# Hybrid layer on 8 cores: loads of tile 1 wait for the key chunk of w_in, three value steps first, new step orders

## The diff under test

SyncE's wait before the first load of tile 1 (and so before all that follows in its list, the gate bias too) is for the key chunk of w_in, where it was for the last value row block. PE takes three value steps of tile 0 ahead of its key steps, where it took one, so they are merged into one run. All five lists of steps are new; they hold the same steps in another order.

```diff
--- before.py
+++ after.py
@@ -79,38 +79,38 @@
 G0 = first_groups()
 
 PE_ORDER = (
-    "bbabbdcchchihccihhichcidhidiodoieopfefelkgpgekclphrbbfrigjdgoobdobplfkcchcjrhkppolcirohhicopfpoodoidfpphikglcieo"
...
+    "bbabbdddcchchichihcchihicihdoiefiefoekolpggekclpfhprbbrigdoojgbdlopbfckchcjrhkoppilcrhhooicfdppidofipopkohglcieo"
...
 ACT_ORDER = (
-    "aaaaaacbbbbbbbccmcdmegdmegdhifjfdhjbikeaafcgfmmcimeabhbjbghjibkmmbmmegccaeghmfimbjdfmmahfjbkmiefadmbgmmehjidmdma"
...
+    "aaaaccbcbbabbbbamcdegdmegdhmifjfdhbjiekaafcmgfmciaembhjbbghijmbkmbegmccmegahmfimbjdfmafhjmbkmeifamdbgmmehijdmmda"
...
 DVE_ORDER = (
-    "bcbcbbccaddddfgfgfbhgifhfghggfjjhfigihibhcchlmnlolumnokkjlufppgujwddqwhbbrksccokddqrufgfsbfowgjjpcuhfwggphqqrrsf"
...
+    "bbjccbabdccdddfgfgfhfgghfghbjfgihfgbhchlcmhnoljliimnokkpuliufugwddwhqrbkbsccokddpqrfsgfjbujfopwgjhpucfwgghqqrsfr"
...
 POOL_ORDER = (
-    "aaaafbcbecbcbbcbccabcadddghhbcgfgaaddgbachhbcbcddbgcbacdegbcghaghbcdagbdchgdbcbchdabcggdbbaccbcdbcbcgdadghgadghd"
...
+    "aaaaebcbcbbccbcbcafbcadhdgdghbcgaadbcadhbchfbcgdbgcdbcgdgabhcaghbcdadbcedaggbhcbcdghbcgbdbccbcdabgcbcdaggdahgdhd"
...
 SP_ORDER = (
-    "afaaaaeccccababccceacdebfdebacadcccbeabdeacbbdacdceceadccdbbceccaedceccadeabcbcdebccadcabeababccddeeccadebccccde"
...
+    "aafcaeaacccabecbcadcabedcbaecdcabcdfcebaaebdbccceacbcdaceccdedbaeadbccccecbdaecddecabecaabcbdacebdeccbccdcacdefc"
...
 
 
 def rows():
@@ -944,7 +944,7 @@
         for st in sp_plan:
             k, n, i = st
             if k == "xd":
-                w.wait_ge(ld_v[7], 0)
+                w.wait_ge(ld_wi[3], 0)
                 w.wait_ge(d_hn, (0, i) if n == 1 and i < 3 else (n, i - 1) if n > 1 and i else (1, 0) if n == 1 else (n - 1, 3))
                 load_x(n, i)
             elif k == "ht":
```

More of the change, by code:

```diff
@@ L92 @@
-ACT_ORDER = (
-    "aaaaaacbbbbbbbccmcdmegdmegdhifjfdhjbikeaafcgfmmcimeabhbjbghjibkmmbmmegccaeghmfimbjdfmmahfjbkmiefadmbgmmehjidmdma"
[L94 to L98, removed]
@@ L99 @@
-DVE_ORDER = (
-    "bcbcbbccaddddfgfgfbhgifhfghggfjjhfigihibhcchlmnlolumnokkjlufppgujwddqwhbbrksccokddqrufgfsbfowgjjpcuhfwggphqqrrsf"
[L101 to L106, removed]
+    "bbabbdddcchchichihcchihicihdoiefiefoekolpggekclpfhprbbrigdoojgbdlopbfckchcjrhkoppilcrhhooicfdppidofipopkohglcieo"
@@ new lines @@
+    "ohqppgiqgkpcqqhooflgppieqcqoopjqhfooklepipecooppjchdphlookpcpoiqhioopccdphiohpcfhpoopdipdioocpchpoiopkhogpieiopf"
+    "oompepqooppqpngoopqoolppqpokplgoopfooppegeopcooppjchcppoohkiflpoopmddpjioophqlnoopcpcpkqpooihqpphooqcooppicphoop"
+    "fpoohpdpoopifooppcpoohpiikpoopdlioolppgpmoopqpoopqpnqkoopgpoopgpoopeooppeoopqppqoopqfpoopgooppqpjoopmkpoeooppelo"
+    "oppfpoopjpopolnopqpoopcopophkpoopgooppigoogpgpepoopcooppfpchoopcpoohphloppofpipkooqpoopcpkooilqqphfpocpoohpjoppq"
+    "kooplifpicidoophejdcidhdkeoplepicqdpoohqcciqhoopfdophpcpiqkoopcpdhhoopigiflppcieoohqckqoidhqqplfpigoopegjoogppcl"
@@ new lines @@
+    "fpoohqkjeipeooppqdklpocchppooqpqooiphccipoochpdoophphficicoophpfihpoopckpoohplieidooikplpdmpgqnpfgoojgpoopqoogpe"
+    "qplpepooeppooqpoodpcpoohmpfpookcnqipcoophcppdoohjipchooppkqoohipplqpoopqoopipcdhpoopfpooicppfoophcpoophlipioopgk"
+    "iooppemppdkoolqnpoopqpooqpepooppopoopfoppjopomlpoopqooppeookppgpoopqpoopfpoopnjoopqppooppkoopqpopooppoqopelpopoo"
+    "pgpoopopoppooppoopgpopooppooppopoopqooppqpopooppoopopqppqqqqq")
+ACT_ORDER = (
+    "aaaaccbcbbabbbbamcdegdmegdhmifjfdhbjiekaafcmgfmciaembhjbbghijmbkmbegmccmegahmfimbjdfmafhjmbkmeifamdbgmmehijdmmda"
+    "bmmgbcihmjbmmmkbbcmmbegmacmcmmbbmhmfmdmjegammdmmlfmmaimmmhjfmimekdmfmdmabgmbmbmhmeijmcmcgmmilbmmbhjmmkmmbmmbamme"
+    "gmmcmmegmmbmmhmmcimmifmmammljmmfmmhmfmadmmjmdmkmmmmfemmagmmmdhmmdimmemmgmmimlmjmbmmmmhfjmmfkfmmdfmmabmemgmmbbmmi"
+    "mmegmmhjmmbhajimkmmbemmgmhmjiembacmdgcbcmchdmijdabkcmbbmmaegcmbmmmbhcmmjfeigbdabmhjckmimeammfdfgfmbmiaehmgmddmjm"
+    "cihmjbbmmkmbmbammbcmmegbbmmegmmbhimjdmchmijmcfkleafmmfmmgamfdmimmdmdmmmbcmmehjblmmbmbmcmgmbmmhjmmimmkmbmmcmegmmb"
+    "emgmbmmimmfhmmjdchmmijmlmkmmdmmmmmemgmmmmmmidmmhmmjfmmemmlmgmmmmmhjmmmmkmmmmdimmmmmmmmffmmmmmmmmmmmmmmmm")
@@ new lines @@
+DVE_ORDER = (
+    "bbjccbabdccdddfgfgfhfgghfghbjfgihfgbhchlcmhnoljliimnokkpuliufugwddwhqrbkbsccokddpqrfsgfjbujfopwgjhpucfwgghqqrsfr"
+    "musnhohjmgunkbhfogcliivhkuvbkcfvgvpqjkrhpblcufvsveogvqelrhublsifogcfugipjfhgviuhffqgghprfsugqhrmhbinojfgfhgcukhl"
+    "hstbuclvvkumnobvjvcukjpieiqeplrklsufqogfrfghbjtsuicghovffvguhvpvgpfhqirfugqbscmjgnrshoiumfgnhihojhutkbvpvucvklkb"
+    "uvlpcqvvrsqrukvbotjsleuloevufgchpkjkuqikklrpjsqrfmbnogffujsgpgcmhnvofhbvujvqgcrfpqsgovhhhfbirjugsclhfgoepeluplhb"
+    "jifuivgcuvqfhfrsvgumgubnofhquvfjgrghuskhchfmnlgovfbjvhupcigvqvpqhbrkclkusrkofuegvsbhoplejiulvfjpgcufvvghqrfhfsgu"
+    "fbiggqrhmfhfugnsghoimfgnhohulihcptkvijuqbckrksvibiocklupveellqjjuvfgtfvhgfursfipgohgfuvghpvvhuigfjqrsqrmsfhignuo"
+    "fgmnhjhokhiultpvuqvprvlsujotvqluvrksuvpovuvuqrlupqksrksvuvvuvvvvv")
@@ L107 @@
 POOL_ORDER = (
-    "aaaafbcbecbcbbcbccabcadddghhbcgfgaaddgbachhbcbcddbgcbacdegbcghaghbcdagbdchgdbcbchdabcggdbbaccbcdbcbcgdadghgadghd"
-    "gbgcbhdcabgcdhbcbcdbgabcdgcbcdggdaghhdgadddggbhchadgadbcbcgbghdhbaccbcdabcgdgdbcdhghabcddggbcgdbcgadbcdbcgbchgah"
-    "bgcdadbcggdhgadhbcgbcdbcbcdbcbbcdacgbchhdggagdadgbgdcbcghbcdbcbhcdgbdgbccgbcdghhdgdgdgdhdghdggdgdgdg")
+    "aaaaebcbcbbccbcbcafbcadhdgdghbcgaadbcadhbchfbcgdbgcdbcgdgabhcaghbcdadbcedaggbhcbcdghbcgbdbccbcdabgcbcdaggdahgdhd"
+    "bcagbdgcbcdhhbcgbdcabgbcdcggbcdadggdhahgdgddbhcaghgddbacbgbhcdhgacbbccdahgdbcgdbchdggabcdgdbcbdgacdgbcdbcbcahhgg"
@@ L111 @@
+    "bcgdagdbcdagghdbhcgbcdbcbcdbcbbcdgcbcgahghdgaadgdgbcdbchdbbcgghbcdbcdcgbgcbcdhhddggdgghdgdhdgdggdgdg")
 SP_ORDER = (
-    "afaaaaeccccababccceacdebfdebacadcccbeabdeacbbdacdceceadccdbbceccaedceccadeabcbcdebccadcabeababccddeeccadebccccde"
-    "facbdacecbbadedcecbaccaccbcdeacbbdedccedeccccdcdcedeeccdcdceecdccecdedd")
+    "aafcaeaacccabecbcadcabedcbaecdcabcdfcebaaebdbccceacbcdaceccdedbaeadbccccecbdaecddecabecaabcbdacebdeccbccdcacdefc"
+    "eacbbaccdebadccebcdcaecacbadbbdecccdceecdecdcedcccecdcceddcedecccecdedd")
```

## The program it belongs to

```python
shift, scale, gate = jnp.split(jax.nn.silu(c) @ w_ada + b_ada, 3, axis=-1)
h = rms_norm(x, norm_g) * (1.0 + scale[:, None, :]) + shift[:, None, :]
z = h @ w_in                                   # (B, 2048, 1024) @ (1024, 3072)
xl, gl, q, k, v, ga = jnp.split(z, cuts, axis=-1)
xl = causal_depthwise_conv(xl, conv_w, conv_b)
y_lru = rg_lru(xl, ...) * jax.nn.silu(gl)      # gates by block-diagonal matmuls, linear recurrence
q, k = rms_norm(q per head, q_norm_g), rms_norm(k per head, k_norm_g)
y_att = moba_attention(q, k, v) * jax.nn.silu(ga)  # own causal block of 256 and the top 3 past blocks
y = jnp.concatenate([y_lru, y_att], axis=-1) @ w_out
out = x + gate[:, None, :] * y
```

## Baseline

| | us |
|---|---|
| time before, median of 3 | 813.94 (lowest 813.4) |
| span of the profiled execution (slowest core, core 4) | 812.6 (cores 804.5 to 812.6) |
| PE busy | 731.0 (90%) |
| ACT busy | 555.8 (68%) |
| DVE busy | 547.3 (67%) |
| POOL busy | 357.6 (44%) |

### One profiled run, no edit

How to read it: one execution, slowest core, us unless ns; L and a number is a source line. 1 busy time by engine, 2 the same in 40 slices (tenths; PEclk the granted TensorE clock), 3 DMA queues, 4 the chain that set the end, 5 groups by cost and what they waited for, 6 DMA issues and landing times.

```text
span 812.6 us, 20177 instructions; the slowest of 8 cores (804.5 to 812.6 us)
## 1 busy us (share of the span) xinstructions
PE 731.0 (90%) x6672; PEld 380.8 (47%) x6672; DVE 547.3 (67%) x1139; ACT 555.8 (68%) x733; POOL 357.6 (44%) x352
## 2 busy tenths in 40 slices
PE   0247988899999999999999999999999999999985
PEld 0223444444455555555545544445554555555442
DVE  1125676888888877766466878887888677753344
ACT  2112565765767879888978866677777678878970
POOL 7107344753683446431316476745661465212110
PEclk9969999999999999999999999999999999999998
DMA  8999956155144603334133153453115211130313
GB/s 177 177 211 167 158 73 117 20 131 134 28 95 115 154 28 73 102 92 105 58 72 69 41 157 102 124 125 123 48 39 153 77 57 38 37 105 6 115 39 128
DMA packets 68167, 78.56 MB, mean 97 GB/s; under 512 B 45921, under 2 KB 52193, under 8 KB 68066
## 3 DMA queue, kind: packets, MB, share of 16 engines
q1 hardware_dynamic: 58178, 62.06, 28.5%
q0 software_dynamic: 9888, 15.21, 12.9%
HBM read 65.18 MB, written 16.78 MB: 101 GB/s over the span
## 4 chain that ended last, share of the span: by engine, by line
PE 75%; DMA 10%; ACT 4%; issue 4%; DVE 3%; POOL 2%; SPq 1%; ACTq 0%; DVEq 0%; POOLq 0%
PE W L397 24%; PE W L528 12%; PE W L420 11%; PE S L488 8%; PE OB L515 8%; DMA WI<-w_in 6%; PE S L494 4%; ACT PT L624 2%; DMA X<-x 2%; PE W L431 2%; PE W L444 2%; PE W L439 1%; DMA out<-X 1%; PE W L426 1%; PE W L410 1%
## 5 line engine op out<-in xcount | busy, mean ns | idle before, releaser
L397 PE MATMUL W<-HT,WI 128*128 128x512 bf16 x1024 | 246.2, 386 | 13.5 <-DMA WI<-w_in 10.4
L624 ACT ACTIVATE PT<-S 128x1024 bf16<-128x1024 f32 x224 | 222.4, 1022 | 44.2 <-PE S L494 24.6
L906 POOL TENSOR_TENSOR PT<-PT,CB 128x512 bf16<-128x512 bf16 x64 | 81.7, 1277 | 199.3 <-ACT PT L620 199.3
L894 POOL TENSOR_TENSOR RSC<-SM 128x8 bf16<-128x8 f32 x64 | 112.3, 1756 | 100.4 <-DVE SM L693 92.8
L397 PEld LDWEIGHTS W<-HT,WI 128*128 128x128 bf16 x1024 | 95.5, 99 | 123.0 <-issue 27.6
L515 PEld LDWEIGHTS OB<-KV,PT 128*128 128x128 bf16 x2176 | 90.5, 97 | 57.9 <-issue 33.9
L515 PE MATMUL OB<-KV,PT 128*128 128x65 bf16 x2176 | 109.1, 194 | 4.5 <-ACT PT L624 2.7
L420 PE MATMUL W<-WI,HT 128*128 128x512 bf16 x480 | 112.6, 379 | 0.1
L488 PE MATMUL S<-QR,KV 64*128 64x256 bf16 (+1 forms) x1152 | 102.4, 266 | 5.5 <-ACT PT L624 5.1
L688 DVE COPY TMP<-W 128x512 f32<-128x512 f32 x64 | 43.8, 688 | 43.7 <-ACT SQ L555 40.3
L528 PE MATMUL W<-WO,YL 128*128 128x512 bf16 x256 | 66.6, 383 | 3.2 <-DMA YA<-Y 2.6
(11 more groups left out here) (115 smaller groups left out, 1011.6 us busy)
## 6 DMA issues: line engine op xcount, KB each, us to landing
X<-x SPq DMA_DIRECT2D x63, 512.0 KB, 4.6
out<-X SPq DMA_DIRECT2D x32, 512.0 KB, 3.2
WI<-w_in POOLq DMA_DIRECT2D x5, 1024.0 KB, 59.0
KV<-w_ada POOLq DMA_DIRECT2D x8, 512.0 KB, 23.1
KV<-w_ada POOLq DMA_DIRECT2D x2, 1024.0 KB, 58.9
WO<-w_out POOLq DMA_DIRECT2D x1, 2048.0 KB, 21.8
WI<-w_in POOLq DMA_DIRECT2D x8, 128.0 KB, 33.4
YA<-Y SPq DMA_TRANSPOSE x64, 3.5
```

The source lines that it names most:

```text
L397: o = e.matmul(wb(st)[:, :], WI[:, kt, ft * 128:(ft + 1) * 128], HT[:, n % 2, kt, :], start=(kt == 0), stop=(kt == 7))
L624: e.activation(PT[:, g % 2, :], S[g % 2][:, :], AF.Exp).then_inc(a_ex.sem, a_ex.tick(g))
L894: e.tensor_tensor(RSC[:, c:c + 8], sm(S_SSQS + c, S_SSQS + c + 8), bcast(sm(S_NHALF), [[0, 8]]), ALU.pow).then_inc(g_rsc.sem, g_rsc.tick(( ...
L906: e.tensor_tensor(p, p, bcast(TRI, [[0, 2], [0, 2], [1, 128]]), ALU.mult).then_inc(g_tri.sem, g_tri.tick(H))
```

## A guess before measuring

TensorE, busy 90% of the span, was taken to bound the kernel. The start could give at most 9 us, 3 us were taken back, and about 6 us should reach the end: 808.0 us, range 801.0 to 814.5.

## On the chip

Change in run time: +3.6%.

The changed kernel takes 842.6 us (median of 4 runs, lowest 841.7) against 813.7 us for the kernel before on the same chip: ratio 1.0362, 95% interval 1.0329 to 1.0396, so 29 us slower. The profiled execution has a span of 841.7 us on core 1 (832.3 to 841.7 us over the cores).

A forecast was written before the change was run, and what follows sets the result against it.

The forecast's parts named there:

- The step that failed: Span after the start: PE-bound with unchanged work, so about 6 us should reach the end, uncertain by a few us.
- strongest way to the other side: Step orders fit worse, or later x and weights stall tile 1: costs above 9 us, end near 817 us.
- nearly all of PE's idle time in the start-up: Whole span: TensorE busy 90%, its idle time nearly all in the start-up, where PE waits for weights.
- The key chunk: Start: other loads held behind the key chunk of w_in, which lands at 52 us, 4 us earlier.
- Two more value steps: Start: two more value steps run while PE would wait, taking about 3.7 us out of the loaded part.
- The first 16 key matmuls at the full clock: Start: 6.47 us at granted clock 0.55 against about 3.6 at full clock; 1 of 2.9 us counted back.
- the 3 us that the prediction took back: After the start: PE meets later chunks sooner and idles 4 us between 62.54 and 84.24; 3 us deducted.
- The later loads of x: Tile 1's x comes some 8 us later, though its normalised rows are wanted only near 82 us.

## Afterwards

### Why the prediction was wrong

The prediction was 808 us (801 to 814.5) where 842.6 us was measured.

**Main cause.** The later part of the new step lists, which say in what order each engine works, costs 26 of the 29 us. With the new wait, the new lists up to about 153 us and the old ones from there on, the kernel took 815.6 us (ratio 1.0041), and with all of the new lists 842.6 us (1.0362). After 130 us PE waits 29.0 us for VectorE where it waited 3.8 us, in 36 waits instead of 11, while its waits for ScalarE, GpSimd and DMA stay within 2.1 us of what they were. Waits arise from the places of steps in lists that are worked through in order. In the longest one, 4.31 us, a transpose stands behind loads in SyncE's list, so VectorE's scaling waits for it, and what PE needs of VectorE stands behind that scaling; the others weren't followed back one by one. Re-ordering SyncE's list alone gave 11 to 13 us back (829.3 us, ratio 1.0221) and took the longest wait away, re-ordering VectorE's alone gave 5 us (837.0 us, ratio 1.0302).

**What of this is open.** Halving six of VectorE's operations narrowed the distance between new and old lists from 29 to 23 us, and to 11 us together with the re-ordered SyncE list. About 3 of those 11 us may be the start, which cost that much with the old rest behind it; the others weren't taken apart. They may lie in PE's new order or in places of the other lists that weren't tried, and the new rest behind the old start wasn't run. Nothing tried here brought the whole of the new lists below about 829 us with all work done.

**The step that failed** was the one that carried the gain to the end: "The remaining span is PE-bound and its work is unchanged, so what is left, about 6 us, should reach the end; the new orders add an uncertainty of a few us either way." With the old lists PE was busy for 98% to 100% of the stretches 200 to 400, 400 to 600 and 600 to 700 us, but that was a property of those lists, not of the work. The same instructions in the new order left it at 93% to 97% there. The term was sized at a few us and measured 26. The prediction did name the right mechanism as its strongest way to the other side, step orders that fit worse, but with costs of a little over 9 us and an end at 817 us, against 26 us measured. It also put nearly all of PE's idle time in the start-up; in the kernel before 54.8 of 81.6 us lie ahead of 130 us, and the third behind it, 26.8 us, is what the new lists made longer.

**The start, part by part.** The key chunk was forecast for 52 us, with the keys 4 us earlier. It was there by 51.7 (56.07 before), but the keys started at 56.7 and not at 52, so these 4 us came to nothing. With the new lists and the old wait the keys started no later (54.5 to 56.1 us over the cores, against 54.7 to 56.7). Two more value steps filled the gap. The first 16 key matmuls at the full clock, forecast to give 1 of 2.9 us back, gave all of it (3.61 us against 6.47, granted clock 1.00 in the stretch ahead against 0.62). But PE began its value steps at 48.1 where it had begun at 42.8, since the scaled transposes of tile 0 came later from VectorE: its scaling of them ran from 40.9 to 47.9 us, with two normalisations of x in between, where it had run from 39.2 to 44.6 in one piece. The later begin goes with PE's last adaLN matmuls, which started at 39.1 instead of 37.4. The value steps then lasted until 56.2, past the time at which the chunk had landed before. Between 62.5 and 84.2 PE was busy for 16.7 us instead of 17.6, about 1 of the 3 us that the prediction took back for short waits there. By the fifth of the 64 attention head groups (136.3 us against 138.8) the changed kernel was 2.5 us ahead, where 6 had been forecast to stay; and the kernel with the new start and the old rest ended 3 us slower than the one before (815.6 us, ratio 1.0041), so not even these 2.5 us reached the end.

**The later loads of x** were forecast to be harmless. With the new lists they are harmless: with the old wait put back into them the kernel took 842.8 us, as with the new one. With the old lists the new wait brought the keys forward to 51.2 us, as forecast, and yet cost 9 us (820.9 us), since ScalarE's list had two squares of tile 1's x ahead of the first square of the keys, and PE waited 9.4 us behind them. Wait and lists belong together in this change, and the prediction, which gave the wait a gain of 4 us, hadn't looked at which list stood behind those loads.

**The clock adds to the longest wait, but isn't what makes the kernel slower.** After the longest of the new waits, 4.31 us at 491 to 495 us, the granted clock was 0.50 for 3.5 us and 0.82 on the mean of the next 5.0 us, 2.7 us more. The Trainium skill, "TensorE: Matmul & The Clock Gate", section "What's actually happening", says that the gate has only the half and the full rate; the 0.50 agrees, and the 0.82 is a mean over both. Over the whole span the clock costs the changed kernel no more than the one before: PE's busy time times the missing share of the clock, taken in stretches of 5 us, adds up to 6.6 us against 7.5 us before the change (after 130 us 5.3 against 4.6). This is an estimate from the traces' mean clock of each stretch. So the clock doesn't explain the 8.4 us by which PE's busy time rose.

**Engines that work in order.** In the longest of the new waits the input of the normalisation that PE needed was ready at 489.3 us; until 494.7 us, 5.4 us long, VectorE was busy with steps that stood ahead of it in its list, the scalings of tile 5 among them. The Trainium skill, "TensorE: Matmul & The Clock Gate", section "Architectural detail: the array is 16× 32×32, not 1× 128×128", calls the queues of ScalarE and VectorE strict FIFO; this trace agrees: these steps ran in the order of the list, though the step behind them was ready.

### What to carry to other kernels

Where five engines follow fixed lists and one of them is 90% busy, as here, its high share can be the fruit of the lists, and a change that replaces all of them puts the whole span at stake, not only the stage that it is meant for: give such a change a wide range to the slow side. Look first at who waits for whom after the stage, and at how long before its use a transfer is issued (7.1 us ahead of need in the old list, too late by 3.17 us in the new one). Change such a kernel in pieces: new start with the old rest, then one engine's list at a time, since a list that removes a wait on one engine can add one on another.

### What was not expected of the hardware

With the old lists and VectorE's work halved in six operations the kernel gained 0.8% (806.9 us, ratio 0.9917), although PE's waits for VectorE stayed at 3.8 us: PE's busy time fell from 731.0 to 727.9 us, its waits for ScalarE from 12.9 to 10.3 and for GpSimd from 2.1 to 0.6. So an engine that the wait table shows as harmless can still hold PE back; that it does so through ScalarE and GpSimd is read from these sums and wasn't tested apart.
